# Cross attention's weights awaited singly, the feed-forward's first scale formed earlier, and the last squares kept in PSUM

## What was changed

1. In cross attention the query and output pieces are awaited one by one, each ahead of the matmuls that use it. VectorE's last additions of the squares before cross attention come ahead of its first copy of a query product.
2. The partition sum for half 0 of the feed-forward's scale moves from ahead of output block 14 of half 1 to ahead of block 10. Its root goes to a bank of its own, and VectorE normalises the first four blocks of half 0 after it has added output block 11. The partition sum for half 1 moves from after `k` 8 to after `k` 12 of the first feed-forward matmuls.
3. At the end of the second tile, squares go to PSUM (into the product's bank) and VectorE alone adds them to one accumulator for each half. The final scaling of half 0 moves from VectorE to ScalarE (gain) and GpSimd (scale), and ScalarE's gains for six blocks of half 1 come earlier.

```diff
     def cross(it):
-        wq = [columns_of("cq", h) for h in range(4)]
+        wq = [weights_later("cq", h) for h in range(4)]
...
-            project([("cq", it, u)], wq[h], lambda i, k: m.hT[:, hf, k, :], lambda i, k: ("h2", it, hf, k))
+            project([("cq", it, u)], weights_at(wq[h], 128), lambda i, k: m.hT[:, hf, k, :], lambda i, k: ("h2", it, hf, k))
...
+                if hf == 1 and c == 10:
+                    token_sums(("RX", it, 0), ring_parts("co", it, CO_RING, 0))
                 if hf == 1 and c == 14:
-                    token_sums(("RX", it, 0), ring_parts("co", it, CO_RING, 0))
+                    reserve("rstd ffn", it)
...
-                wc += [weights("co", q).rearrange("p (k c) -> p k c", c=512) for q in range(4)]
+                wc += [weights_later("co", q) for q in range(4)]
...
-            if k == 8 and between:
+            if k == 12 and between:
                 token_sums(*between)
...
+                if (hf, c) == (1, 11):
+                    for early in range(4):
+                        normalise(it, 0, early)
+
+        add_squares("out", it, OUT_RING, OUT_RING.tail, m.sq2)
...
         for hf in range(2):
-            for c in range(16):
+            for c in range(0 if hf else 4, 16):
                 normalise(it, hf, c)
...
-LAST_RING = SquareRing([(hf, "pool" if hf else "dve") for hf, c in CO], 4, closed=(15,))
+LAST_RING = SquareRing([(hf, "dve") for hf, c in CO], 2)
...
             for hf in range(2):
                 for c in range(16):
-                    i = 16 * hf + c
                     last_add(it, hf, c)
-                    add_squares("last", it, LAST_RING, LAST_RING.after[i], m.sq4)
-                    if hf == 1 and c >= 1:
-                        dve.wait_ge("rstd", it, "fin", 0)
-                        final_chunk(it, 0, c - 1, m.rstd[:, 0, :])
-            final_chunk(it, 0, 15, m.rstd[:, 0, :])
-            add_squares("last", it, LAST_RING, LAST_RING.tail, m.sq4)
+                    if c >= 2:
+                        add_bank_squares(it, c - 1, hf)
+                add_bank_squares(it, 15, hf)
...
+    def weights_later(*key):
+
+        b.pieces.append(key)
+        return len(b.pieces) - 1
+
+    def weights_at(n, c):
+        pe.wait_ge("w", n)
+        return m.wb[:, n % NBUF, :].rearrange("p (k c) -> p k c", c=c)
```

More of the change, by code:

```diff
@@ L807, in outputs @@
                     pe.wait_ge("oc", it, 4 * hf + k)
-                    mm = e.matmul(out, wc[q][:, c % 4, k * 128:(k + 1) * 128], m.qcT[:, k, hf, :], start=k == 0, stop=k == 3)
+                    mm = e.matmul(out, weights_at(wc[q], 512)[:, c % 4, k * 128:(k + 1) * 128], m.qcT[:, k, hf, :], start=k == 0, stop=k == 3)
                 mm.then_inc(*made("co", it, hf, c))
@@ L1156, in normalise @@
         dve.wait_ge("mm", "cq", it, 4 * hf + 3)
-        e.scalar_tensor_tensor(m.hT[:, hf, c, :], m.xT[:, hf, c, :], m.gain(2, c), m.bank(b.bank[("RX", it, hf)]), ALU.mult, ALU.mult).then_inc(
-            *dve.tick("h3", it, hf, c, empties=("RX", it, hf) if c == 15 else None))
+        key = ("RX", it, 1) if hf else ("rstd ffn", it)
+        e.scalar_tensor_tensor(m.hT[:, hf, c, :], m.xT[:, hf, c, :], m.gain(2, c), m.bank(b.bank[key]), ALU.mult, ALU.mult).then_inc(
+            *dve.tick("h3", it, hf, c, empties=key if c == 15 else None))
     def cross(it):
@@ L1198, in cross @@
             if t == 1:
-                add_squares("out", it, OUT_RING, OUT_RING.tail, m.sq2)
                 dve.wait_ge("rq", it, 0)
@@ L1528, in last_add, with add_bank_squares @@
         dve.wait_ge(*added_before(it, LASTG, hf, c))
[L1529 to L1540, removed]
+        e.tensor_tensor(x, bank, x, ALU.add).then_inc(*dve.tick("x3", it, LASTG, hf, c, empties=key if c == 0 else None))
+    def add_bank_squares(it, c, hf):
+        key = ("last", it, c, hf)
+        name, i, before = ("final", 2 * c + hf, 2) if it + 1 < NT else ("last", 16 * hf + c, 1)
+        a = m.acc_of((hf, "dve"), name)
+        dve.wait_ge("sq", name, it, i)
+        dve.wait_ge("sq" if c == 1 else "sum", name, it, i - before)
+        e.tensor_tensor(a, m.bank(b.bank[key]), a, ALU.add).then_inc(*dve.tick("sum", name, it, i, empties=key))
     def ffn(it):
@@ L1561, in ffn @@
                 if c >= 2:
-                    add_bank_squares(it, c - 1)
-            add_bank_squares(it, 15)
+                    for hf in range(2):
+                        add_bank_squares(it, c - 1, hf)
+            for hf in range(2):
+                add_bank_squares(it, 15, hf)
         else:
@@ L1849, in outputs @@
             for c in range(4 * q, 4 * q + 4):
-                if hf == 1 and c == 14:
-                    scale_of_h3(it, 0)
+                if hf == 1 and c == 10:
+                    for emptied in b.known.emptied[b.known.before[("rstd ffn", it)]] if b.known else ():
+                        act.wait_ge(*emptied)
+                    rsqrt(("RX", it, 0), m.bank(b.bank[("rstd ffn", it)]), product("RX", it, 0), None, "rstd", it, "ffn", 0)
                 x = m.xT[:, hf, c, :]
@@ L1930, in ffn, with gain_of @@
         half = FGROUPS[LASTG] // 2
+        def gain_of(hf, c):
+            o = m.xT[:, hf, c, :]
+            e.activation(o, o, AF.Copy, scale=m.gain(3, c)).then_inc(*act.tick("fin gain", it, hf, c))
         if it + 1 < NT:
@@ L1948, in ffn @@
                     act.wait_ge("x3", it, LASTG, hf, c)
-                    square("last", it, LAST_RING, 16 * hf + c, m.xT[:, hf, c, :], m.sq4)
+                    dst = m.acc_of((hf, "dve"), "last") if c == 0 else m.bank(b.bank[("last", it, c, hf)])
+                    e.activation(dst, m.xT[:, hf, c, :], AF.Square).then_inc(*act.tick("sq", "last", it, 16 * hf + c))
+                    if hf == 1 and c >= 1:
+                        gain_of(0, c - 1)
+                    if hf == 1 and c >= 4 and c % 2 == 0:
+                        gain_of(1, POOL_FINAL[c // 2 - 2])
+                    if hf == 1 and c == 15:
+                        gain_of(0, 15)
                     if hf == 1 and c == 0:
                         rsqrt(("RL", 0), m.rstd[:, 0, :], product("RL", 0), None, "rstd", it, "fin", 0)
-            for c in POOL_FINAL:
-                o = m.xT[:, 1, c, :]
-                e.activation(o, o, AF.Copy, scale=m.gain(3, c)).then_inc(*act.tick("fin gain", it, 1, c))
             bank, ln = product("RL", 1), m.rstd[:, 1, :]
@@ L2199, in ffn, with final @@
                 weights(2)
+        def final(hf, c):
+            o = m.xT[:, hf, c, :]
+            pool.wait_ge("fin gain", it, hf, c)
+            pool.wait_ge("rstd", it, "fin", hf)
+            e.tensor_tensor(o, o, m.rstd[:, hf, :], ALU.mult).then_inc(*pool.tick("final", it, hf, c))
         if it + 1 < NT:
@@ L2211, in ffn @@
                         weights()
-                    add_squares("last", it, LAST_RING, LAST_RING.after[16 * hf + c], m.sq4)
-            add_squares("last", it, LAST_RING, LAST_RING.tail, m.sq4)
+                    if hf == 1 and c >= 1:
+                        final(0, c - 1)
+            final(0, 15)
             for c in POOL_FINAL:
[L2215 to L2218, removed]
+                final(1, c)
     for it in range(NT):
```

## The program it belongs to

```python
h = rms_norm(x, g_mix[l])
z = h @ w_in[l]
q, k, v, cu, cb, cc, gl = jnp.split(z, IN_SPLITS, axis=-1)
y_attn = windowed_gqa_sink(q, k, v, sink[l]) @ w_attn_out[l]
y_conv = (cb * short_conv_centred(cc * cu, conv_w[l])) @ w_conv_out[l]
g_a, g_c = jnp.split(jax.nn.sigmoid(gl + b_gate[l]), 2, axis=-1)
x = x + (g_a * y_attn + g_c * y_conv) @ w_o[l]
x = x + memory_cross_attention(rms_norm(x, g_cross[l]), rms_norm(mem, g_mem[l]), w_cq[l], w_ckv[l], w_co[l])
hf = rms_norm(x, g_ffn[l])
x = x + (jax.nn.silu(hf @ w_gate[l]) * (hf @ w_up[l])) @ w_down[l]
return rms_norm(x, g_final)
```

## Where the time went without the edit

| what | value |
|---|---|
| time, median of 3 | 3332.78 us (3331.07 to 3334.28) |
| the profiled execution | 3336.2 us; span of its slowest core 3334.1 us |
| granted TensorE clock, mean | 0.985 of full speed on that core |
| busy | TensorE 96%, VectorE 62%, GpSimd 33%, ScalarE 30% |
| chain that ended last | TensorE 84%, VectorE 6%, issue 4%, ScalarE 2%, DMA 2% |
| TensorE idle ahead of L526 (`token_columns`) | 3.1 us in 2 waits, for VectorE's L966 |
| TensorE idle ahead of L707 (`half_of_pair`) | 11.0 us in 2 waits, put down to VectorE's L1157 |
| 3321 to 3328 and 3328 to 3335 us | DMA at 294 and 306 GB/s |

### One profiled run, no edit

The page is one execution under the profiler, slowest core; times in us unless marked ns, Lnnn a source line. Parts: engine busy times, 40 slices in busy tenths (PEclk is TensorE's granted clock), DMA queues, the critical chain, the costliest instruction groups (busy, mean ns, idle before and its releaser), DMA issues.

```text
span 3334.1 us, 50139 instructions; the slowest of 8 cores (3315.7 to 3334.1 us)
## 1 busy us (share of the span) xinstructions
PE 3185.6 (96%) x15474; PEld 1474.2 (44%) x15474; DVE 2060.2 (62%) x3311; ACT 1013.9 (30%) x1925; POOL 1103.5 (33%) x1156
## 2 busy tenths in 40 slices
PE   5899999998999999999989999999989999999997
PEld 3455444444344444444444444444444444444443
DVE  5755565565766564755467657556577665665646
ACT  4333222245322222222452432232452222222223
POOL 1555111134433231322365541112461332332314
PEclk9999999999999999999999999999999999999998
DMA  8444455483354545555675334556534554545457
GB/s 202 70 77 79 77 87 88 83 187 54 67 86 76 92 87 88 89 86 90 145 167 109 64 64 76 89 87 137 119 51 76 88 87 80 95 83 93 86 88 183
DMA packets 106239, 319.49 MB, mean 96 GB/s; under 512 B 11904, under 2 KB 16384, under 8 KB 105984
## 3 DMA queue, kind: packets, MB, share of 16 engines
q0 software_dynamic: 72720, 260.11, 46.1%
q1 hardware_dynamic: 33264, 56.19, 5.6%
HBM read 559.55 MB, written 16.78 MB: 173 GB/s over the span
## 4 chain that ended last, share of the span: by engine, by line
PE 84%; DVE 6%; issue 4%; ACT 2%; DMA 2%; POOL 0%; SPq 0%; DVEq 0%; ACTq 0%; POOLq 0%
PE ps L893 59%; PE ps L493 16%; PE ps L707 3%; DMA arena<-xT 1%; PE ps L808 1%; PE ps L509 1%; PE ps L753 1%; DMA arena<-wp 1%; DVE arena L1368 1%; ACT arena L1844 1%; DVE arena L1341 1%; PE ps L562 1%; PE ps L555 1%; PE ps L546 0%; PE ps L517 0%
## 5 line engine op out<-in xcount | busy, mean ns | idle before, releaser
L893 PE MATMUL ps<-arena 128*128 128x512 bf16 x9856 | 2134.6, 379 | 24.6 <-ACT ps L1873 13.7
L893 PEld LDWEIGHTS ps<-arena 128*128 128x128 bf16 x9856 | 961.1, 98 | 1197.1 <-issue 47.2
L1991 POOL DMA_DIRECT2D arena<-wp x504 | 276.9, 550 | 1541.7 <-PE ps L893 1134.2
L493 PE MATMUL ps<-arena 128*128 128x512 bf16 x3008 | 674.7, 384 | 27.7 <-DVE arena L1540 8.0
L493 PEld LDWEIGHTS ps<-arena 128*128 128x128 bf16 x3008 | 295.6, 99 | 388.1 <-issue 56.4
L1873 ACT ACTIVATE ps<-ps 128x512 f32<-128x512 f32 x234 | 136.2, 582 | 1024.9 <-PE ps L893 773.4
L1320 DVE TENSOR_TENSOR ps<-ps,arena 128x512 f32<-128x512 f32 x140 | 97.6, 699 | 399.8 <-PE ps L893 399.8
L1387 DVE TENSOR_TENSOR arena<-ps,arena 128x512 f32<-128x512 f32 x376 | 244.7, 683 | 124.3 <-PE ps L893 124.3
L2198 POOL TENSOR_TENSOR arena<-arena 128x512 f32<-128x512 f32 x160 | 210.4, 1334 | 178.9 <-ACT arena L1880 118.0
L1357 DVE TENSOR_TENSOR arena<-ps,arena 128x512 f32<-128x512 f32 x140 | 96.7, 691 | 224.8 <-PE ps L893 224.8
L1231 DVE TENSOR_TENSOR arena<-arena 128x1024 bf16<-128x1024 bf16 (+2 forms) x220 | 193.6, 894 | 8.6 <-DMA arena<-wp 8.6
(11 more groups left out here) (154 smaller groups left out, 2337.6 us busy)
## 6 DMA issues: line engine op xcount, KB each, us to landing
arena<-wp POOLq DMA_DIRECT2D x472, 512.0 KB, 5.4
arena<-xT SPq DMA_DIRECT2D x128, 256.0 KB, 14.0
outT<-arena SPq DMA_DIRECT2D x64, 256.0 KB, 3.2
arena<-wp POOLq DMA_DIRECT2D x32, 384.0 KB, 4.8
arena<-cs SPq DMA_DIRECT2D x4, 576.0 KB, 12.9
arena<-memT SPq DMA_DIRECT2D x16, 128.0 KB, 3.1
arena<-xT SPq DMA_DIRECT2D x16, 64.0 KB, 14.4
arena<-cst SPq DMA_DIRECT2D x1, 192.0 KB, 9.1
```

Of the source, the lines that this page charges most:

```text
L493: mm = e.matmul(out[i][:, 0:N], w[:, k0 + k, :], rhs(i, k), start=k == 0, stop=k == KC - 1)
L893: mm = e.matmul(out, w[:, k, :], m.rhs(quad, name, k), start=k == 0 and name in ("M1", "M5"), stop=k == n - 1, skip_group_check=True)
L1991: e.dma_start(out=m.wb[:, i % NBUF, 0:ne], in_=d.wp[PIDX[pieces[i]], :, 0:ne]).then_inc(*event)
```

## On the chip

The edit hardly moved the run time (-0.34%).

The whole change takes 3322.39 us (median; the kernel before 3333.85 us beside it), a ratio of 0.9966 with a 95% interval of 0.9954 to 0.9977: 11 us faster. The ratios, and the medians and mean spans further on, leave out executions in which the cores of a die ran disturbed at a lower clock, and of the run with the weight issued first the rows and stage times are those of cores 4 to 7, since its profile caught the other four so.

The account below looks back on a forecast made before the run. The prediction took TensorE (96% busy) to bound the kernel. Its terms, -6.5 - 9 + 6 - 4 = -13.5 us, gave about 3319 us, range 3309 to 3327.

Parts of the forecast that it names:

- The weight, not the normalised block, held the first query matmul: Cross attention's start: TensorE waited for the fourth query weight; awaiting weights singly wins 6.5 us (first tile) and 9 (second).
- slow matmuls after the columns: Cross attention, second tile: matmuls after the token columns also ran slow, so the gain there was taken as 9 us.
- The softmax chain and GpSimd's additions would pass the head start on: Cross attention: its head start, 6.5 and 9 us, was counted in full rather than absorbed by softmax or GpSimd's square additions.
- the other side: Rival: softmax chain or GpSimd's square additions absorb cross attention's head start, both later sums cost 3 us: 3333 us; same 0.10.
- The early scale wins nothing, because the last up weight holds the feed-forward's start: Feed-forward's start: the last up weight, not issued earlier, holds the matmuls, so early normalised blocks gain nothing.
- The later sum for half 1 costs 3 us in each tile: Feed-forward: half 1's sum comes 3.5 us later and its VectorE normalising follows; charged +3 us for each tile.
- The end wins 4 us: Kernel's end: backlog gone, VectorE's addition in place of GpSimd's and one matmul win 4 us, mostly passed on by output transfers.
- one matmul for two: Kernel's end: the last sum, which took two matmuls, would take one; part of the 4 us taken there.

## Review

### Why the prediction was right

**The main cause is that cross attention no longer waits for all four query weights before its first matmul.** TensorE had stood 3.7 to 3.8 us there in each tile (mean of 8 cores), until 0.35 us after the fourth weight's landing, and then run at a low clock; now 15 of the 16 matmuls of the first projection run in that time and the last waits 0.84 us. With this part alone on the kernel before, the token columns (the matmuls that sum squares for cross attention's scale) begin 7.9 us after the last matmul ahead of cross attention instead of 13.7, the feed-forward 6.7 and 6.0 us earlier, and the kernel takes 0.9942 of its time (0.9918 to 0.9966). By the stages that is 13 us, where the whole change (0.9966 of the time before) keeps 9.5. The part also puts VectorE's last additions of squares earlier; about 1.5 of the 5.8 us won at the columns should be theirs (the 1.54 us for which the columns had waited for them in every tile), which no run tried by itself.

- *The weight, not the normalised block, held the first query matmul.* Right. I had counted 6.5 us for the first tile and 9 for the second; the means are 6.4 and 6.1. The second is the term that was mis-sized: I took one core's slow matmuls after the columns for all. On that core, the slowest, the feed-forward did begin 8.7 us earlier in the second tile (84.1 for 92.8), but it was the latest of the eight. Before, the columns began anywhere from 11.9 to 14.8 us after the last matmul ahead of cross attention, by core and tile; now 7.91 to 7.93 in all 16 tiles.
- *The softmax chain and GpSimd's additions would pass the head start on* (the other side had them absorb it). Right: 5.8 us at the columns became 6.4 and 6.1 at the feed-forward. That rival's 3333 us was also added up too low: with the end's 4 us in it, no gain in cross attention and 6 us of charge come to 3335.
- *The early scale wins nothing, because the last up weight holds the feed-forward's start.* Right. Four normalised blocks were ready 4.4 to 8.0 us ahead of the first matmul in all 16 tiles, and with half 1's sum back in its old place, taking the early scale out left idle time and kernel time as they were (3312.4 us without it, 3313.6 with it). The first matmul began 0.66 to 0.76 us after that weight's landing in all 88 tiles read, of six traces. Issuing that weight ahead of GpSimd's additions shortened the idle time by 1.9 and 1.4 us on the four cores read, where making the blocks earlier had not.
- *The later sum for half 1 costs 3 us in each tile.* Right: the stretch from the feed-forward's first matmul to its first block product grew from 30.4 and 31.1 to 33.9 and 33.7 us, and with the sum put back where it was it is 30.5 and 30.3. That move gives back half of what the single waits win.
- *The end wins 4 us.* It wins 3.1: from the last product to the end 20.7 us for 23.9. The backlog and GpSimd's addition went as counted (the last sum begins 2.57 us after the last product, not 5.92). But "one matmul for two" was misread: half 1 had a single accumulator before too, and one float32 sum shows as two instructions. It takes 2.05 us at the low clock that follows idle time and 1.10 where the clock holds, which in the changed kernel it did on one core; on the other seven the sum still took 1.93 to 2.05 us.

The sum came to -13.5 us; the stages moved by 9.5, the mean span of a core by 9.9 and the slowest core by 11. The 4 us between the sum and the stages are the second tile's 9 for 6.1 and the end's 4 for 3.1.

For the time of a weight's transfer the Trainium skill, "DMA: Bandwidth & Descriptors", section "Anatomy of one DMA — SWDGE (gpsimd) path", gives 2.0 us plus the bytes at 436 GB/s; for the 512 KB that land that is an estimate of 3.2 us, and for the 1 MB of float32 that is read 4.4 us. The page of the kernel before has 5.4 us from issue to landing (median of 472), so the measurement decides.

### What to carry to other kernels

Wait for each weight ahead of the matmul that uses it, not for a group ahead of the first: here the wait cost 3.7 to 3.8 us and then slow matmuls in each tile. Before making an operand earlier, find which operand comes last: here the profile named VectorE ahead of the feed-forward, and the time from a weight's landing to the first matmul (0.66 to 0.76 us, with the blocks early or late) named the weight. And when a sum is moved later to be safe, follow what it releases: half 1's sum moved by four steps of 0.87 us, and the first block product came 2.6 to 3.5 us later.

### What the runs showed that I had not expected

- A stretch can lose 3.5 us with no wait listed: 76 matmuls in 20.04 us, against 92 in 20.03 with half 1's sum put back where it was. The Trainium skill, "Perfetto Trace Analysis", in its opening note, says that matmul busy time is a bad metric of how close a kernel is to roofline, because matmuls are pipelined. The trace agrees: a matmul is recorded with 0.38 us (median) and the next can begin 0.22 us after it, so a wait of 0.23 us hardly shows, TensorE counts as busy nearly throughout, and only the count of matmuls in the stretch tells.
- The single wait took the scatter away with the idle time: before, the token columns began 11.9 to 14.8 us after the last matmul ahead of cross attention, now 7.91 to 7.93 us on all cores and tiles.
- From issue to first matmul the last up weight took under 6.2 us in two thirds of the tiles, but up to 7.3 in others with the same 6.0 to 6.1 us since the issue before it, and 7.31 to 8.45 us in the first tile when it was issued ahead of the additions. From landing to first matmul it was 0.66 to 0.76 us throughout, so the scatter is the transfer's. What slows it stays open.
